# Last output-projection block taken tile by tile with routing beside it, and the last two expert pairs combined by products

**Trace summary.** One profiled execution on the slowest core, in us unless ns is written; L12 is line 12 of the kernel. 1 busy time (PEld: TensorE's weight loads), 2 busy tenths in 40 slices (PEclk: granted clock), 3 DMA queues, 4 the chain that ended last, 5 costly groups with the idle time before them and its releaser, 6 DMA issues.

```text
span 519.5 us, 6524 instructions
## 1 busy us (share of the span) xinstructions
PE 451.1 (87%) x2246; PEld 284.2 (55%) x2246; DVE 237.9 (46%) x617; ACT 143.7 (28%) x244; POOL 81.8 (16%) x82
## 2 busy tenths in 40 slices
PE   4899999999999699992789999999999998787821
PEld 3688888888888588892333334433433433233320
DVE  3736838347845744127243245336434622011196
ACT  3464336344262532654001110111111010111014
POOL 1403535002500300011111020110110011100000
PEclk9899999999999899995579999999999999899975
DMA  8523398622122139954779999999999999997624
GB/s 312 176 67 98 101 375 266 204 89 62 62 81 81 40 112 399 380 219 187 285 303 375 413 422 417 417 419 419 419 417 420 421 419 420 417 419 291 237 95 162
DMA packets 33402, 141.80 MB, mean 273 GB/s; under 512 B 5809, under 2 KB 6081, under 8 KB 21088
## 3 DMA queue, kind: packets, MB, share of 16 engines
q1 hardware_dynamic: 28224, 132.13, 64.5%
q0 software_dynamic: 4720, 9.14, 5.1%
q10 hardware_dynamic: 432, 0.19, 0.1%
HBM read 134.04 MB, written 14.68 MB: 286 GB/s over the span
## 4 chain that ended last, share of the span: by engine, by line
PE 74%; SPq 8%; DVE 8%; DMA 7%; issue 2%; ACT 1%; DVEq 0%; POOLq 0%; ACTq 0%
PE ps_bank L1713 17%; PE ps_bank L1662 11%; PE ps_bank L1664 11%; PE ps_bank L1663 11%; PE ps_bank L1741 8%; DMA sb_wgu<-in_w_expert_up 5%; SPq L637 3%; PE ps_bank L1724 3%; PE ps_bank L1546 3%; PE ps_bank L1706 3%; SPq L644 2%; SPq L634 2%; PE ps_bank L1557 2%; PE ps_bank L1628 2%; DVE sb_x L1456 1%
## 5 line engine op out<-in xcount | busy, mean ns | idle before, releaser
L1713 PE MATMUL ps_bank<-sb_wgu,sb_xsT 128*64 128x512 f32 x512 | 123.4, 622 | 10.0 <-DMA sb_wgu<-in_w_expert_up 9.1
L1713 PEld LDWEIGHTS ps_bank<-sb_wgu,sb_xsT 128*64 128x64 f32 x512 | 38.7, 142 | 77.2 <-issue 76.9
L1662 PE MATMUL ps_bank<-sb_w_hi,sb_hT_hi 128*128 128x512 f32 x176 | 71.7, 407 | 2.2 <-DVE sb_w_lo L1072 2.2
L1664 PE MATMUL ps_bank<-sb_w_hi,sb_hT_lo 128*128 128x512 f32 x176 | 69.7, 396 | 0.0
L1663 PE MATMUL ps_bank<-sb_w_lo,sb_hT_hi 128*128 128x512 f32 x176 | 69.6, 396 | 0.0
L1741 PE MATMUL ps_bank<-sb_wd,sb_actT 128*64 128x512 f32 x256 | 60.3, 613 | 9.0 <-DVE sb_actT L1417 5.1
L1072 DVE SCALAR_TENSOR_TENSOR sb_w_lo<-sb_w_raw,sb_gmix,sb_w_hi 128x512 fp32r<-128x512 f32 x44 | 38.2, 887 | 50.8 <-ACT sb_w_hi L770 50.7
L1411 DVE TENSOR_TENSOR sb_acts<-sb_silu_g,ps_bank 128x256 f32<-128x256 f32 x16 | 6.7, 421 | 117.4 <-ACT sb_silu_g L883 117.4
L770 ACT ACTIVATE sb_w_hi<-sb_w_raw,sb_gmix 128x512 fp32r<-128x512 f32 x44 | 31.4, 721 | 64.4 <-PE ps_bank L1664 38.5
L883 ACT ACTIVATE sb_silu_g<-ps_bank 128x256 f32<-128x256 f32 x16 | 6.2, 385 | 143.0 <-PE ps_bank L1713 143.0
L1007 POOL DMA_INDIRECT sb_xs<-hx_rows,sb_row_of x16 | 16.3, 1018 | 160.3 <-DVE sb_row_of L1347 141.8
(11 more groups left out here) (194 smaller groups left out, 584.8 us busy)
## 6 DMA issues: line engine op xcount, KB each, us to landing
sb_wgu<-in_w_expert_gate_up SPq DMA_DIRECT2D x32, 1024.0 KB, 16.1
sb_wgu<-in_w_expert_up SPq DMA_DIRECT2D x32, 1024.0 KB, 18.9
sb_wd<-in_w_expert_down SPq DMA_DIRECT2D x32, 1024.0 KB, 21.3
sb_w_raw<-in_w_in SPq DMA_DIRECT2D x44, 256.0 KB, 3.1
y_rows<-sb_wide SPq DMA_DIRECT2D x16, 256.0 KB, 4.1
sb_w_raw<-in_w_out SPq DMA_DIRECT2D x16, 256.0 KB, 2.7
sb_y_in<-y_rows SPq DMA_DIRECT2D x8, 512.0 KB, 7.2
sb_x<-in_x SPq DMA_DIRECT2D x4, 512.0 KB, 6.0
```

The lines of the kernel that those rows point to most:

```text
L1662: pe.matmul(dst, high[:, k, tokens(t)], w_hi_of(g), start=first, stop=False)
L1664: ins = pe.matmul(dst, low[:, k, tokens(t)], w_hi_of(g), start=False, stop=last)
L1713: ins = pe.matmul(gate_up_bank[half, :], xsT[:, k, half], wgu[slot][:, :, k, :], start=(k == 0), stop=(k == ND - 1))
```

**Old kernel.**

| what | value |
|---|---|
| time, median of 3 | 520.4 us |
| the profiled execution's own time | 521.34 us |
| span of its trace | 519.5 us |
| TensorE busy | 451.1 us (87%) |
| VectorE busy | 237.9 us (46%) |
| ScalarE busy | 143.7 us (28%) |
| mean granted clock of TensorE | 0.938 |
| DMA share, 192 to 216 us | 0.95 to 1.03 in slices of 4 us |
| DMA share, 440 to 472 us | 0.99 to 1.04 in slices of 4 us, 409 to 429 GB/s |
| `y_in` pieces issued | from 484.62 us on |

**Reference program.**

```python
h = rmsnorm(x, norm_mix_gain)
proj = h @ w_in                                   # 1024 x 3072, six blocks of 512 columns
q, k, v, gate, u, vs = split(proj)
mix = concat([retention(q, k, v, gate), spatial_gating(gelu(u), gelu(vs))])
x = x + mix @ w_out                               # 1024 x 1024, two blocks of 512 columns
t = rmsnorm(x, norm_ffn_gain)
group = argmax(t @ w_rg + b_rg)                   # one of 4 groups
top2 = top_k(logits of the group's 8 experts, 2)  # gates: group weight * softmax of the two
y = sum over the two experts of gate * ((silu(t @ w_gate) * (t @ w_up)) @ w_down)
out = rmsnorm(x + y, final_norm_gain)
```

**Patch.** The last block of w_out (steps 56 to 63) runs tile by tile: for each token tile all eight weight pieces, so all eight split pieces must exist at once; four of them get places of their own in ring slot 3 (`late_hi`, `late_lo`), as do two of the scaled-row tiles. The transposes of `x`, the router logits and the routing (`route(t)`) are placed between these turns, tile by tile. The residual of the block before (`residual(0, t)`) is taken after the last `w_low`. Slot 3's expert weights are issued later, the last part after `hx_rows` is stored.

At the end, pairs 14 and 15 are the ones combined by products and pairs 0 to 13 are sent; the gate and up weights of pair 15 come in two halves; rows read back are added tile by tile between the products' sums, and each tile is normalised when it is whole. The crowded branch gets its own final norm and store, behind the normal store.

```diff
-SUMMED = NGROUP - 1
+SUMMED = 2
 SENT = NPAIR - SUMMED
+LATE = NSTEP - ND
+END = LATE + NT * ND
...
-        beside += [(58 + t, ("xT", t, 0)) for t in range(NT)]
-        beside += [(NSTEP - 1, ("logits", t, 0)) for t in range(2)]
-        beside += [(NSTEP, ("xT", t, 1)) for t in range(2)]
...
+        beside += [(LATE + 4 + 2 * t, ("xT", t, 0)) for t in range(NT)]
+        beside += [(LATE + 9, ("logits", 0, 0)), (LATE + 11, ("xT", 0, 1)),
+                   (LATE + 13, ("logits", 1, 0)), (LATE + 15, ("logits", 0, 1)),
+                   (LATE + 18, ("xT", 1, 1)), (LATE + 20, ("logits", 2, 0)),
+                   (LATE + 22, ("logits", 1, 1)), (LATE + 26, ("xT", 2, 1)),
+                   (LATE + 28, ("logits", 3, 0)), (LATE + 29, ("logits", 2, 1)),
+                   (END, ("xT", 3, 1)), (END, ("logits", 3, 1)), (END, ("ranks",))]
...
         def by_sums(r, q):
-            if isinstance(r, int):
-                return r == NGROUP - 1 and q == LAST - 1
-            return q == 0
+            return isinstance(r, int) and GP * r + q >= SENT
...
+        def raw_user(g):
+            return None if g < ND else g - ND if g < ND + RAW else g - RAW
+
         def slot_user(g):
-            return None if g < ND else g - ND if g < ND + RAW else g - RAW
+            if LATE <= g < LATE + RAW:
+                return None
+            return g - ND if g >= LATE else raw_user(g)
...
SyncE:
             down(2, 2, s_wd[1])
-            gate_up(3, 3, s_wgu[1])
-            down(3, 3, s_wd[1])
-
+            for t in range(NT - 1):
+                store_hx(t)
             main.wait_full(sp, (NB - 1, NT - 1))
+            gate(3, 3, s_wgu[1])
+            store_hx(NT - 1)
+            up(3, 3, s_wgu[1])
             gate_up(4, 4, s_wgu[2])
             down(4, 4, s_wd[2])
-            for t in range(NT):
-                sp.wait_ge(s_hx, t + 1)
-                sp.dma_start(hx_rows[tokens(t), :], hx[:, t, :]).then_inc(s_hxout, 16)
+            sp.wait_ge(s_hxout, 16 * NT)
+            down(3, 3, s_wd[1])
             sp.wait_ge(s_xs[0], 16)
...
-            group(NGROUP - 1, LAST - GP)
+            sp.wait_ge(s_gu, NPAIR - GP)
+            for half in range(2):
+                for i in range(2):
+                    for m, w in ((0, w_gate), (1, w_up)):
+                        sp.dma_start(wgu[i][:, m, half_rows(half)], w[NE - 2 + i][:, half_rows(half)]
+                                     ).then_inc(s_wlast[half], 16)
+            sp.wait_ge(s_down, 2 * (NPAIR - GP))
+            for i in range(2):
+                down(i, NE - 2 + i, s_wd[0])
 
             sp.wait_ge(s_down, 2 * (NPAIR - 2))
             sp.wait_ge(s_sent, 16 * SENT)
...
VectorE:
-                if g == 59:
-                    residual(0)
-
+            for t in range(NT):
+                residual(0, t)
...
             for t in range(NT):
+                residual(1, t)
+                if 0 < t < NT - 1:
+                    route(t - 1)
+                if t == NT - 1:
+                    route(NT - 2)
+                rstd(1, slice(t, t + 1), 1 + t + 1).then_inc(s_rstd, 1)
+            route(NT - 1)
...
             def group(r, pairs):
                 for q in range(pairs):
                     if before_by_sums(r, q):
-                        add_pair(r, q - 1, 0, EARLY_SUMS)
+                        add_pair(0)
+                        add_back(0)
                     multiply(r, q)
-                    if before_by_sums(r, q):
-                        add_pair(r, q - 1, EARLY_SUMS, SUMS)
...
-            add_back(0)
-            add_back(1)
-            dve.wait_ge(s_back, TOPK * NT)
-            add_pair(NGROUP - 1, LAST - 1, banks=last_sum_bank)
+            dve.wait_ge(s_gain, 16)
+            add_last(0)
+            add_last(1)
+            add_back(2)
+            add_last(2)
+            finished(0)
+            add_back(3)
+            add_last(3)
+            for t in range(1, NT):
+                finished(t)
...
TensorE:
+            for turn in range(LATE, END + 1):
+                if turn < END:
+                    t, k = divmod(turn - LATE, ND)
+                    step(LATE + k, (t,))
+                while todo and todo[0][0] == turn:
+                    do(todo.pop(0)[1])
...
             def pair_gate_up(r, q):
...
+                if before_by_sums(r, q):
+                    for i in range(SUMS):
+                        pair_sum(0, i)
+                if last:
+                    pe.wait_ge(s_wlast[0], 64)
```

More of the change, by code:

```diff
@@ L58 @@
 SUMS = 2 * NT
-EARLY_SUMS = 6
 VALUES = 6
@@ L325, in build @@
         kvt = place("kvt", [P, H, DH], F32, rows + 112 * KiB)
+        late = ring + 3 * slot_size
+        late_hi = place("late_hi", [P, RAW, R], F32R, late)
+        late_lo = place("late_lo", [P, RAW, R], F32R, late + 8 * KiB)
+        hx = [place(f"hx{t}", [P, D], F32, offset)
+              for t, offset in enumerate((late + 16 * KiB, late + 20 * KiB, arena + 4 * KiB,
+                                          arena + 8 * KiB))]
         outrow = place("outrow", [P, NT, D], F32, ring)
@@ L435, in build @@
         g_prep = sem("general_preparation_steps")
+        g_ss = sem("general_squares_summed")
+        g_sd = sem("general_deviation_made")
+        g_rstd = sem("general_final_scale_made")
+        g_out = sem("general_rows_finished")
+        g_stored = sem("general_output_stored")
+        s_wlast = [sem(f"last_weights_loaded{half}") for half in range(2)]
         s_zero = sem("zero_tile_made")
@@ L568, in wait_down_read @@
             after(eng, s_y, r, 2, sent_before(r, q))
-            after(eng, s_ylo, r, 2, sums_before(r, q))
+            if sums_before(r, q):
+                eng.wait_ge(s_ylo, 2 * sums_before(r, q))
         def comes(r, q):
@@ L606, in w_hi_of @@
         def w_hi_of(g):
+            if LATE <= g < LATE + RAW:
+                return late_hi[:, g - LATE, :]
             return first_hi[:, g - RAW, :] if RAW <= g < ND else w_hi[:, g % RAW, :]
         def w_lo_of(g):
+            if LATE <= g < LATE + RAW:
+                return late_lo[:, g - LATE, :]
             return first_lo[:, g - RAW, :] if RAW <= g < ND else w_lo[:, g % RAW, :]
@@ L646, in _ @@
             for g, (b, k) in enumerate(STEPS):
-                if slot_user(g) is not None:
-                    sp.wait_ge(s_whi, slot_user(g) + 1)
-                    sp.wait_ge(s_wlo, slot_user(g) + 1)
+                if raw_user(g) is not None:
+                    sp.wait_ge(s_whi, raw_user(g) + 1)
+                    sp.wait_ge(s_wlo, raw_user(g) + 1)
                 if b < NB_IN:
@@ L719, in _ @@
                     sp.dma_start(y_in[:, pick, t, :], y_rows[row:row + P, :]).then_inc(s_yin[t], 16)
-            sp.wait_ge(s_down, 2 * NPAIR)
+            for t in range(NT):
+                sp.wait_ge(s_out, t + 1)
+                sp.dma_start(out[0, tokens(t), :], outrow[:, t, :]).then_inc(s_stored, 16)
+            sp.wait_ge(s_stored, 16 * NT)
             with if_crowded(sp):
@@ L728, in _ @@
                     down(0, e, g_w)
[L729 to L732, removed]
+                for t in range(NT):
+                    sp.wait_ge(g_out, t + 1)
+                    sp.dma_start(out[0, tokens(t), :], outrow[:, t, :]).then_inc(g_stored, 16)
+                sp.wait_ge(g_stored, 16 * NT)
         @block.scalar
@@ L847, in _ @@
                         transposed_high("mT", mT_hi, t, 0)
[L848 to L858, removed]
+            act.activation(root_loaded[:], eps, ACT.Sqrt)
+            act.wait_ge(s_cleared, 16 * 2 * ND)
+            for t in range(NT):
+                main.wait_read(act, (NB - 2, t))
+                half_squares(t, 0)
                 read_aux(("xT", t, 0), xT[:, half_rows(0), tokens(t)])
@@ L867, in _ @@
                 deviation(1, slice(t, t + 1), half_ss[:, 1, t:t + 1], half_ss[:, 2, t:t + 1])
[L868 to L872, removed]
+                if t == 2:
+                    act.wait_ge(s_wlo, NSTEP)
+                if t == NT - 1:
+                    main.wait_full(act, (NB - 1, NT - 1))
+                act.wait_ge(s_rstd, t + 1)
+                act.activation(hx[t][:], x[:, t, :], ACT.Copy, scale=stat[:, 5, t:t + 1]
                                ).then_inc(s_hx, 1)
@@ L912, in _ @@
             group_loop(act, group)
+            act.activation(root_again[:], eps, ACT.Sqrt)
+            for t in range(NT):
+                act.wait_ge(s_added, SUMS * (SUMMED - 1) + 2 * t + 2)
+                sum_squares(t, 2, xs[0][:])
+                act.wait_ge(s_ss, NT + t + 1)
+                deviation(2, slice(t, t + 1), stat[:, 6, t:t + 1], eps)
             with if_crowded(act):
@@ L923, in _ @@
                 act.wait_ge(g_added, SUMS * NE * NWIN)
[L926 to L936, removed]
+                for t in range(NT):
+                    if t:
+                        act.wait_ge(g_ss, t)
+                    act.activation(xs[0][:], x[:, t, :], ACT.Square, accum_out=stat[:, 6, t:t + 1]
```

(152 more changed lines are left out.)

36 lines of the change are left out of this document (13 added, 23 removed).

**Outcome.** Run time went up by 2.3%.

The changed kernel took 532.8 us (median of 4 runs, 531.01 to 533.79) against 520.7 us (4 runs): 12.1 us more, ratio 1.0234 with a 95% interval of 1.0196 to 1.0271. The profiled execution took 533.79 us, its span 532.0 us against 519.5 us.

The account below looks back on a forecast made before the run. The prediction took the weight stream to bound the kernel from the first pair's gate and up products to the last weights. Late start, two more pairs sent and end summed as 520.4 + 8 + 1.5 - 3 = 527 us, range 517 to 534.

Parts of the forecast that it names:

- The stand in the last block: Last projection block, fifth turn: TensorE waits some 7 us for a residual that VectorE takes behind the last low part.
- The gather beside the late weights: First gather, ahead of the first pair: meets slot 3's and 4's late weights, some 2 us over 4.47 us.
- Routing by tile: Last projection block: the routing of three tiles is hidden; the last tile's routing still ends about 6 us later.
- The premise, that all work ahead of the pairs counts through the moment of the first pair: Ahead of the pairs: changes count through when the weight stream starts, 261.9 us, end of first gate and up products.
- The stream start and the two more pairs sent: From the first pair on: the weight stream starts 8 us later, and two more pairs sent add 1 to 2 us.
- The end of the kernel: Last pairs: some 6 us off VectorE's part, some 3 us more for pair 14's sums, net 3 us saved.

Follow-up runs that it names:

- the front half alone: Kernel before with only the last output-projection block by token tiles, routing beside it and slot 3 loaded late; end as before: 532.26 us, ratio 1.0245.

**Why the prediction was right in its direction and short in its size.**

The change was forecast to cost about 7 us (527 us, range 517 to 534), by a late start of the weight stream, the stretch from the first pair on in which DMA is full. It cost 12.1 us, 532.8 us. The main cause is the turned projection block: with the block and the routing of the change alone the kernel took 532.3 us against 518.6 us, 13.6 us more. About half of the loss is the order in which SyncE issues the last weight pieces of w_out, and TensorE's stand that comes of it. The rest is, by the bytes moved, mostly expert weights that are loaded later; no run took that apart.

**The stand in the last block: right, and dearer than its idle time.** The forecast was 7 us of waiting at the block's fifth turn (a turn is one weight piece times one token tile), because the last raw pieces of w_out queue behind 5 MB of weights for experts 1 and 2, and the first residual waits for the last low part. The profile shows TensorE idle for 6.7 us until 213.01 us, and the last pieces in flight until 210.25 us and just behind. The full price was higher: the first gather started 8.9 us later than before (254.08 against 245.21 us), where 6 us were forecast. With the pieces issued ahead of the experts' weights, and the weights of ring slot 4 and the last part of slot 3 held back until the first gather had landed, a profile that agreed with the changed one up to that block had the gather 9.3 us earlier. Of the 2 to 3 us over the idle time, the granted clock shows most: 0.50 behind the stand, products at 0.43 us instead of 0.23 us from 214.1 to 216.6 us and transposes at 1.09 us instead of 0.44 us. With only the order of the issues changed the kernel took 524.7 us, ratio 1.0121 [1.0059, 1.0184] to the kernel before on its chip, where the changed kernel had 1.0282 [1.0244, 1.0319] on another; with the weights held as well it took 526.3 us against 533.4 us on one chip, 7.1 of 14.7 us. So about half of the loss is that order. The Trainium skill (DMA: Bandwidth & Descriptors, section Queues, rings and completion order) says that each DMA engine takes the descriptors of one ring in order, and that SyncE has one ring on each; the trace agrees: a piece issued at 198.85 us behind the experts' weights was 11.40 us under way, where the median piece of w_out took 2.9 us.

**The gather beside the late weights: right in kind, twice the size.** Forecast were 2 us more for the first gather; it took 8.69 us instead of 4.47 us, 4.2 us more, at a DMA share of 0.98 to 1.00. With those weights held back until it had landed it took 4.38 us. The Trainium skill (the same page and section) says that a DMA engine takes turns between its queue rows packet by packet; a gather that takes twice as long beside SyncE's full queue fits that. The 4 us can't simply be had back: with them gained the kernel took 526.3 us, no less than the 524.7 us without, since 4 MB of weights then went out later.

**Routing by tile: two tiles were hidden, not three.** The forecast hid the routing of three tiles. VectorE routes tile 2 only between the last residual and the last tile's scale (243.65 to 246.2 us in the changed kernel) and then the last tile (246.35 to 248.9 us), 2.5 us each. Before, one pass over four tiles took 4.3 us (235.72 to 240.0 us). With the pieces ahead and the weights held the gather started at 244.81 us, against 245.21 us before: without the stand, the whole rearrangement of block and routing is worth 0.4 us, and 0.9 us when the 0.5 us between the two profiles ahead of the block (177.60 and 177.10 us at the first w_out product) are allowed for.

**The premise, that all work ahead of the pairs counts through the moment of the first pair: true only in part.** With the pieces ahead and the weights held, the first pair's products started at 252.04 us, in the kernel before at 252.53 us, and still the kernel took 526.3 us against 518.7 us. What fits the times better is the bytes that are still to come once DMA is full. In the first 300 us the kernel before moved 205 GB/s, the changed kernel 187 GB/s (its second profile 189), which is 5.4 MB less (4.8); with the front half alone it was 188 GB/s, with the pieces ahead and the weights held 199 GB/s, 1.8 MB less (with the pieces ahead alone 205 GB/s, in a profile that ran 2.8 us early). From 300 to 400 us each of these profiles moves 417 to 419 GB/s, and at that rate, as an estimate, 5.4 MB are 13 us and 1.8 MB are 4 us. With the 1.3 to 3.5 us of the kernel's end, 4 us come near to the 7.7 us that are left. Slot 3 holds split weight pieces and scaled rows during the block, so its 3 MB can't be loaded there as before; no run gave them a place elsewhere, so that they are the 4 us is argued and not shown.

**The stream start and the two more pairs sent: 8 us and 1 to 2 us forecast, 13.7 us and 1 to 2 us measured.** The first pair's products ended at 275.61 us instead of 261.93 us, the stand and the gather together. Pair 14's products were 15.4 us late. With the end of the change alone, where the first pair starts as before, they were 1.2 us late, most likely the price of the extra rows in the stream. Between the profile of the front half alone and the two of the whole change they ended 2.1 and 1.2 us later (483.76 against 485.8 and 484.9 us).

**The end of the kernel: this step missed.** Forecast was 3 us saved: 6 us less on VectorE, 3 us more for pair 14's eight sums (the products that add its results into `x`). With the last pairs' half of the change alone the kernel took 522.1 us against 518.6 us, ratio 1.0049 [1.0017, 1.0081]: it costs 1 to 4 us. The part behind pair 15's first products is 7.6 us shorter (29.9 us instead of 37.5 us), more than forecast. But pair 15's products start 6.7 us late there: 1.2 us of stream and 5.5 us of sums, since a sum of 0.7 us and an addition of 0.7 us wait for each other through two banks. The sums are the term that was mis-sized, 5.5 us for 3 us. From the last row scaled to the end of the span it took 5.2 us instead of 3.1 us; 1.2 us of that is a longer last store (3.5 us of wait instead of 2.3 us), which the changed kernel didn't show. The rest, 0.8 to 0.9 us, is in the changed kernel too; the crowded branch's test now stands behind the store, and that it is the cause wasn't tested. Together 1.2 + 5.5 - 7.6 + 2.1 = 1.2 us, and the spans differ by 1.3 us (520.8 and 519.5 us). The profiled execution before, 521.34 us, was among the long ones, so the medians lie further apart, 3.5 us; where in the kernel that remainder of 2 us lies stays open.

Beside the front half the end does no better: the profile of the front half alone has a span of 531.1 us, the two of the whole change 532.0 and 531.1 us. There too the sums put 5.5 us between the products of pairs 14 and 15 (12.3 us instead of 6.8 us), the part behind is 7.6 us shorter and the end 0.8 us longer. Against the kernel before, the changed kernel's profile gives 2.9 us back from pair 14's start to the end of the span (from 15.4 to 12.5 us late), which looks like the 3 us forecast; with the end alone it gave nothing back (1.2 us late at both marks, to 0.1 us), with 1.2 us more in the last store and pair 14's products at 8.8 us instead of 7.1 us. That agreement is luck.

Putting the sums between pair 15's steps doesn't mend it (534.7 us): the products end 2.1 us earlier, and VectorE, which adds the first tile's rows read back ahead of the activations' product, gives them back.

**Why 13.6 and 3.5 us don't add up.** The front half alone cost 13.6 us, the end alone 3.5 us, both together 14.7 us (533.4 us against 518.7 us, on another chip). In the spans of the profiles the end costs 1.3 us alone and 0.0 to 0.9 us beside the front half. The interval of the end alone reaches from 0.9 to 4.2 us, so most of the gap of 2.4 us may be noise; this stays open.

**What to carry to other kernels.**

When a block is turned from weights-outer to tile-outer, every weight piece is wanted at its start: look at what the queue holds ahead of the last piece, and issue the pieces before bulk loads that nobody needs yet. An instruction placed early in a queue (a transpose, a row addition) brings its producer's wait forward with it; here one transpose waited for a residual that stood behind all weight splitting. And what is saved ahead of a saturated stream counts only if the bytes don't move into the stream: here the first pair was brought back to its old start, and the kernel still took 7.7 us more, of which the end of the kernel explains 1.3 to 3.5 us.

**What the runs showed of the hardware.**

- A stand of 6.7 us cost TensorE more than its length: the granted clock was 0.50 (1.2 GHz) in the 4 us behind it, and a product took 0.43 us instead of 0.23 us.
- The same first gather took 4.38 to 4.48 us on a quiet queue (three profiles) and 8.39 to 8.69 us beside SyncE's weights (five profiles), with no case between.
- The part ahead of the change varied by itself: one profile of eight reached the first w_out product at 174.91 us, the others at 176.87 to 177.75 us, 2 to 3 us later, with the same instructions up to there. A single profile can so show 3 us that no edit made.
